# Key and value columns of w_in loaded ahead of its query columns, gate slabs an iteration later

## The diff under test

The host stores w_in's columns in another order: keys and values of both mixers first (1280 columns, KV), then the queries (1024). The load of each slice is split in two; the key and value halves come among slabs 3 to 7 and the query halves later, into buffers of their own where needed, and their casts stand at the ends of iterations 0 and 1. Gate slabs 8 to 11 move from iterations 0, 1, 2, 3 to 1, 2, 3, 3. The loads of g1 and g2 rows wait for the last query cast. The memset of vaug moves behind the first casts. Apart from the loading, the second half of the transposed tile pair of iteration 5 is taken by ScalarE instead of VectorE, and in every iteration mixer B's output square and its roots stand between the copy and the square of chunk 2.

```diff
-            load_win(0)
+            load_keys(0)
             load_x(1)
+            load_keys(1)
             for q in range(3, 8):
                 load_slab(q)
-                load_win(q - 2)
-            load_win(6)
-            load_win(7)
+                load_keys(q - 1)
+            load_keys(7)
+            load_rope(0)
             e.dma_start(out=gA[:]...)
-            load_rope(0)
+            load_x(2)
+            for i in range(4):
+                load_queries(i)
             load_rope(1)
             e.dma_start(out=gB[:], in_=gainsB_d).then_inc(d_gB, 16)
-            load_x(2)
+            load_slab(8)
             load_x(3)
+            for i in range(4, 8):
+                load_queries(i)
             e.dma_start(out=esink[:], ...)
-            load_slab(8)
             load_slab(9)
             load_slab(10)
-            sp.wait_ge(s_cast[7], 1)
-            e.dma_start(out=g1_bc[:], ...)
-            e.dma_start(out=g2_bc[:], ...)
             for it in range(LAST):
...
-                if 0 <= it <= 4:
-                    load_slab(11 + it)
+                if 1 <= it <= 5:
+                    load_slab(10 + it)
+                if it == 2:
+                    sp.wait_ge(s_castq[7], 1)
+                    e.dma_start(out=g1_bc[:], ...)
+                    e.dma_start(out=g2_bc[:], ...)
...
 # GpSimd
-            pool.wait_ge(s_cast[0], 1)
             e.memset(vcaug[:], 1.0).then_inc(s_vone, 1)
-            e.memset(vaug[:], 1.0).then_inc(s_vone, 1)
...
+                if it == 0:
+                    pool.wait_ge(s_castk[0], 1)
+                    pool.wait_ge(s_castq[0], 1)
+                    e.memset(vaug[:], 1.0).then_inc(s_vone, 1)
...
 # TensorE
-                c0 = (0, 512, 768, 1280, 1792)[c]
+                c0 = (1280, 0, 1792, 256, 768)[c]
...
-                    pe.wait_ge(s_cast[k], 1)
+                    pe.wait_ge((s_castq if c in (0, 2) else s_castk)[k], 1)
...
-                    if it < 4:
+                    for q in {1: (8,), 2: (9,), 3: (10, 11)}.get(it, ()):
                         pe.wait_ge(s_srep, 1)
                         pe.wait_ge(s_row, 1)
-                        slab(8 + it, pss[0], srep)
+                        slab(q, pss[0], srep)
...
 # ScalarE: in take_chunk, between the copy and its square
+                if then is not None:
+                    then()
...
+                def squares():
+                    if 0 <= m < NT:
+                        o_square_b(m)
+                    roots1(it + 3, 0 if x + 2 < NX else 1, 2 if 0 <= m < NT else 1)
                 if 2 <= x < NX:
-                    take_chunk(x, 2)
-                if 0 <= m < NT:
-                    o_square_b(m)
-                roots1(it + 3, 0 if x + 2 < NX else 1, 2 if 0 <= m < NT else 1)
+                    take_chunk(x, 2, squares)
+                else:
+                    squares()
...
-                if it in (1, 3):
+                if it in (1, 3, 5):
                     take_xnT((it + 1) // 2)
+                if it < 2:
+                    cast_q(4 * it)
+                    cast_q(4 * it + 2)
...
+            def cast_q(i):
+                act.wait_ge(d_wq[i], 16)
+                e.copy(w_in[:, i, KV:INC], wfq[i]).then_inc(s_castq[i], 1)
...
 # VectorE
-                if it % 2 and 5 <= it < NX - 1:
+                if it % 2 and 7 <= it < NX - 1:
                     take_xnT((it + 1) // 2, 1)
...
+                    if it < 2:
+                        cast_q(4 * it + 1)
+                        cast_q(4 * it + 3)
```

More of the change, by code:

```diff
@@ L17 @@
 INC = 2304
+KV = 1280
 FH = 2816
@@ L327, in build @@
     wf = [sb("vals", "wf0", [128, INC]), sb("keys", "wf1", [128, INC]), sb("keys", "wf2", [128, INC]), sb("wout", "wf3", [128, INC]),
-          sb("xpath", "wf4", [128, INC]), sb("xpath", "wf5", [128, INC]),
+          sb("xpath", "wf4", [128, KV]), sb("xpath", "wf5", [128, KV]),
           nc.alloc_sbuf_tensor_at("t_wf6", [128, INC], F32, offset=region["scores"][0] + RP * 2048)]
     wf.append(nc.alloc_sbuf_tensor_at("t_wf7", [128, INC], F32, offset=region["wout"][1]))
-    again("vals", "keys", "wout")
+    wfk = [w[:, 0:KV] for w in wf]
+    wfq = [wf[i][:, KV:INC] if i not in (4, 5) else None for i in range(8)]
+    wfq[4] = sb("keys", "wf4q", [128, INC - KV])[:]
+    wfq[5] = sb("res", "wf5q", [128, INC - KV])[:]
+    again("vals", "keys", "wout", "res")
     qT = sb("keys", "qT", [128, RQ, 8, 128], BF16)
@@ L334, in build @@
     kTa = sb("keys", "kTa", [128, RK, 128], BF16)
+    region["keys"][1] = region["keys"][0] + 22528
     kcTb = sb("keys", "kcTb", [128, 4, CTX], BF16)
@@ L390, in build @@
         d_wf = [sem("d_wf%d" % i) for i in range(8)]
-        s_cast = [sem("s_cast%d" % i) for i in range(8)]
+        d_wq = [sem("d_wq%d" % i) for i in range(8)]
+        s_castk = [sem("s_castk%d" % i) for i in range(8)]
+        s_castq = [sem("s_castq%d" % i) for i in range(8)]
         d_maskA = sem("d_maskA")
@@ L473, in load_xres @@
                 sp.wait_ge(d_xs, 16 * m)
+                sp.wait_ge(s_castq[5], 1)
                 sp.wait_ge(s_x2sq, m)
@@ L487, in load_xin, with load_keys, load_queries @@
                 e.dma_start(out=xin[t % 2][:], in_=xs_d[t * 128:(t + 1) * 128, :]).then_inc(d_xin[t % 2], 16)
-            def load_win(i):
-                e.dma_start(out=wf[i][:], in_=win_d[i * 128:(i + 1) * 128, :]).then_inc(d_wf[i], 16)
+            def load_keys(i):
+                e.dma_start(out=wfk[i], in_=win_d[i * 128:(i + 1) * 128, 0:KV]).then_inc(d_wf[i], 16)
+            def load_queries(i):
+                e.dma_start(out=wfq[i], in_=win_d[i * 128:(i + 1) * 128, KV:INC]).then_inc(d_wq[i], 16)
             e.dma_start(out=cTs[:], in_=cT_d).then_inc(d_cT, 16)
@@ L498, in sp_program @@
             e.dma_start(out=cols[:], in_=cols_d).then_inc(d_cols, 16)
-            load_win(0)
+            load_keys(0)
             load_x(1)
+            load_keys(1)
             for q in range(3, 8):
                 load_slab(q)
-                load_win(q - 2)
-            load_win(6)
-            load_win(7)
+                load_keys(q - 1)
+            load_keys(7)
+            load_rope(0)
             e.dma_start(out=gA[:].rearrange("p a b d -> p (a b d)"), in_=gainsA_d.partition_broadcast(128)).then_inc(d_gA, 16)
-            load_rope(0)
+            load_x(2)
+            for i in range(4):
+                load_queries(i)
             load_rope(1)
             e.dma_start(out=gB[:], in_=gainsB_d).then_inc(d_gB, 16)
-            load_x(2)
+            load_slab(8)
             load_x(3)
+            for i in range(4, 8):
+                load_queries(i)
             e.dma_start(out=esink[:], in_=sink_d.partition_broadcast(128)).then_inc(d_sink, 16)
-            load_slab(8)
             load_slab(9)
             load_slab(10)
-            sp.wait_ge(s_cast[7], 1)
-            e.dma_start(out=g1_bc[:], in_=bmod_d[:, 2 * D:3 * D].partition_broadcast(128)).then_inc(d_g1, 16)
-            e.dma_start(out=g2_bc[:], in_=bmod_d[:, 5 * D:6 * D].partition_broadcast(128)).then_inc(d_g2, 16)
             for it in range(LAST):
@@ L527, in sp_program @@
                     load_rope(it + 2)
-                if 0 <= it <= 4:
-                    load_slab(11 + it)
+                if 1 <= it <= 5:
+                    load_slab(10 + it)
+                if it == 2:
+                    sp.wait_ge(s_castq[7], 1)
+                    e.dma_start(out=g1_bc[:], in_=bmod_d[:, 2 * D:3 * D].partition_broadcast(128)).then_inc(d_g1, 16)
+                    e.dma_start(out=g2_bc[:], in_=bmod_d[:, 5 * D:6 * D].partition_broadcast(128)).then_inc(d_g2, 16)
                 if 8 <= it < 18:
@@ L583, in load_bias @@
                         pool.wait_ge(s_col, 1)
-                        pool.wait_ge(s_cast[6], 1)
+                        pool.wait_ge(s_castq[6], 1)
                     elif j < VERSIONS[v - 1][1]:
@@ L965, in roots2, with take_chunk @@
                 e.activation(rs2[:, c0:c1], ln2[:, c0:c1], AF.Exp, scale=-0.5).then_inc(s_rs2, 1)
-            def take_chunk(x, c):
+            def take_chunk(x, c, then=None):
                 src = banks6[TURN["chunk", x, c]]
@@ L975, in take_chunk @@
                 if c in (1, 4):
-                    act.wait_ge(s_vone, 3)
+                    act.wait_ge(s_vone, 2 if x < 2 else 3)
                     if x >= 2 + RKV:
@@ L1001, in take_xnT @@
                 act.wait_ge(s_mod1, 3)
-                if p == 2:
-                    act.wait_ge(s_C, c_count(1, 4))
+                if p >= 2:
+                    act.wait_ge(s_C, c_count(2 * p - 3, 4))
                 for i in range(4):
@@ L1108, in cast @@
                 act.wait_ge(d_wf[i], 16)
-                e.copy(w_in[:, i, :], wf[i][:]).then_inc(s_cast[i], 1)
+                e.copy(w_in[:, i, 0:KV], wfk[i]).then_inc(s_castk[i], 1)
+            def cast_q(i):
+                act.wait_ge(d_wq[i], 16)
```

(15 more changed lines are left out.)

## What the kernel has to compute

```python
mod = silu(c) @ w_mod + b_mod              # w_mod 1024 x 6144: sh1, sc1, g1, sh2, sc2, g2
h   = rms_norm(x) * (1 + sc1) + sh1        # hc for the context with silu(c_ctx)
q_a, k_a, v_a, q_b, k_b, v_b = split(h @ w_in, [512, 128, 128, 512, 512, 512])   # w_in 1024 x 2304
q, k = rms_norm per head of 64; rotary on q_a, k_a
o_a = window attention (|i-j| <= 128, 8 heads on 2 key heads, sink) + all context keys
o_b = 2-D neighbourhood attention (8 x 16 window, position bias) + all context keys
x   = x + g1 * (concat(rms_norm(o_a), rms_norm(o_b)) @ w_out)
h2  = rms_norm(x) * (1 + sc2) + sh2
out = x + g2 * ((silu(h2 @ w_gate) * (h2 @ w_up)) @ w_down)      # hidden 2816
```

## Where the time went without the edit

| what | value |
|---|---|
| median of 3 runs | 1893.67 us (1893.59 to 1895.09) |
| the profiled execution | 1893.82 us, span 1892.3 us on the slowest core (1879.5 to 1892.3) |
| TensorE busy | 1719.2 us, 91% |
| VectorE busy | 932.1 us, 49% |
| ScalarE busy | 795.0 us, 42% |
| DMA | 169.11 MB, mean 89 GB/s |
| TensorE busy, 0 to 20 us and 20 to 40 us | 9.71 and 10.07 us |
| TensorE busy, 600 to 850 us | 219.83 us |

### Profiler output for the unedited kernel

One profiled execution on the slowest core, in us unless ns is written; L12 is line 12 of the kernel. 1 busy time (PEld: TensorE's weight loads), 2 busy tenths in 40 slices (PEclk: granted clock), 3 DMA queues, 4 the chain that ended last, 5 costly groups with the idle time before them and its releaser, 6 DMA issues.

```text
span 1892.3 us, 34416 instructions; the slowest of 8 cores (1879.5 to 1892.3 us)
## 1 busy us (share of the span) xinstructions
PE 1719.2 (91%) x12538; PEld 849.3 (45%) x12538; DVE 932.1 (49%) x1673; ACT 795.0 (42%) x1356; POOL 64.6 (3%) x81
## 2 busy tenths in 40 slices
PE   5796788888888888887699999999999999999999
PEld 2443444444444444444444444444444444444444
DVE  1266788868867777776533233232323333333222
ACT  2366778867768877877732010110101101011010
POOL 1000000000000000000110000000000000000000
PEclk8898999999999999998799999999999999999999
DMA  9854433323124321119883301203011030210201
GB/s 286 284 147 103 110 104 115 116 70 115 71 71 107 91 71 59 49 59 169 167 165 81 111 24 64 70 1 123 12 67 67 1 123 12 78 56 12 78 1 67
DMA packets 61476, 169.11 MB, mean 89 GB/s; under 512 B 5504, under 2 KB 22528, under 8 KB 60288
## 3 DMA queue, kind: packets, MB, share of 16 engines
q1 hardware_dynamic: 42752, 144.04, 22.0%
q0 software_dynamic: 18560, 22.87, 8.3%
HBM read 156.21 MB, written 33.55 MB: 100 GB/s over the span
## 4 chain that ended last, share of the span: by engine, by line
PE 63%; ACT 11%; issue 10%; DVE 10%; DMA 4%; SPq 1%; DVEq 0%; ACTq 0%; POOLq 0%
PE p_po L929 16%; PE p_pss L911 16%; PE p_pss L906 16%; ACT t_P L1133 5%; PE p_fb L742 5%; PE p_fb L707 4%; PE p_po L854 2%; DMA t_stage<-w_mod 2%; PE p_pss L663 1%; DVE t_P L1241 1%; PE p_pss L827 1%; ACT t_raw L992 1%; DVE t_T L1187 1%; ACT t_junk L1024 1%; DVE t_xnT L1172 1%
## 5 line engine op out<-in xcount | busy, mean ns | idle before, releaser
L1148 ACT ACTIVATE t_sg<-p_pss 128x512 f32<-128x512 f32 x176 | 105.1, 597 | 779.9 <-PE p_pss L906 764.5
L1133 ACT ACTIVATE t_P<-p_pss 128x1024 bf16<-128x1024 f32 x378 | 380.0, 1018 | 114.8 <-PE p_pss L833 56.5
L911 PE MATMUL p_pss<-t_xn2T,t_wu 128*128 128x512 bf16 x1408 | 334.2, 380 | 4.2 <-DVE t_actT L1492 4.2
L906 PE MATMUL p_pss<-t_xn2T,t_wg 128*128 128x512 bf16 x1408 | 332.6, 379 | 0.0
L1492 DVE TENSOR_TENSOR t_actT<-p_pss,t_sg 128x512 bf16<-128x512 f32 x176 | 121.7, 692 | 409.8 <-PE p_pss L911 403.3
L929 PE MATMUL p_po<-t_wd,t_actT 128*128 128x512 bf16 x1408 | 305.2, 379 | 0.0
L707 PE MATMUL p_fb<-t_w_in_bf,t_xnT 128*128 128x512 bf16 (+1 forms) x1168 | 267.4, 364 | 3.0 <-ACT t_raw L992 1.3
L911 PEld LDWEIGHTS p_pss<-t_xn2T,t_wu 128*128 128x128 bf16 x1408 | 138.0, 98 | 171.5 <-issue 6.3
L929 PEld LDWEIGHTS p_po<-t_wd,t_actT 128*128 128x128 bf16 x1408 | 137.7, 98 | 166.1
L906 PEld LDWEIGHTS p_pss<-t_xn2T,t_wg 128*128 128x128 bf16 x1408 | 136.5, 98 | 159.1
L1503 DVE TENSOR_TENSOR t_tmp<-p_po,t_g_bc 128x512 f32<-128x512 f32 x64 | 44.3, 692 | 212.5 <-PE p_po L929 212.5
(11 more groups left out here) (149 smaller groups left out, 1503.7 us busy)
## 6 DMA issues: line engine op xcount, KB each, us to landing
t_stage<-w_mod SPq DMA_DIRECT2D x24, 1024.0 KB, 9.3
t_xt<-x SPq DMA_DIRECT2D x32, 512.0 KB, 4.2
t_xres<-x SPq DMA_DIRECT2D x32, 512.0 KB, 3.5
xs_scratch<-t_xres SPq DMA_DIRECT2D x32, 512.0 KB, 2.6
t_xin<-xs_scratch SPq DMA_DIRECT2D x32, 512.0 KB, 4.4
t_xrs<-xs_scratch SPq DMA_DIRECT2D x32, 512.0 KB, 3.7
out<-t_xrs SPq DMA_DIRECT2D x32, 512.0 KB, 2.6
t_wf<-w_in SPq DMA_DIRECT2D x8, 1152.0 KB, 20.8
```

What stands on the lines that cost most here:

```text
L906: mm = e.matmul(pg[J % 2], wg[g][:, k, jj * 128:(jj + 1) * 128], xn2T[blk % 2][:, k, :], start=(k == 0), stop=(k == 7))
L911: mm = e.matmul(pu[J % 2], wu[g][:, k, jj * 128:(jj + 1) * 128], xn2T[blk % 2][:, k, :], start=(k == 0), stop=(k == 7))
L1133: e.activation(P[:, G % RP, :], pss[G % 2][:], AF.Exp).then_inc(s_P, 1)
L1148: e.activation(sg[:], pg[J % 2], AF.Silu).then_inc(s_sg, 1)
```

## A guess before measuring

Transfers were taken to bound the first 110 us, the part the change acts on. From 1893.7 us, 8 for the start, 1 for the transpose and 2 for the output square gave 1882.7; forecast 1882.5 us, range 1874 to 1889.5.

## Measured

New time over old: 0.9936, so faster.

The changed kernel took 1881.36 and 1884.65 us, against 1893.59 to 1897.09 us in four runs of the kernel before: ratio 0.9936, 95% interval 0.9919 to 0.9953, so about 12 us less. In a later series the same kernel had the ratio 0.9924, 0.9910 to 0.9939.

What follows compares the result with a forecast made beforehand.

Steps and rivals of the forecast that it cites:

- The start: First 110 us: 1.97 MB less ahead of slab 7 brings the first projection 6 us sooner; 8 us counted in all.
- The gate slabs one iteration later: Slab 8 leaves iteration 0, iteration 2 begins about 3.7 us sooner; paid for in iteration 3, so half counted.
- The third transpose's half on ScalarE: Between 110 and 200 us: moving the second half to ScalarE shortens the 6.3 us wait for t_xnT; 1 us counted.
- The output square between copy and square: Mixer B's scale comes one 0.63 us square sooner; 13.1 us of merge-transpose waits mostly become other waits; 2 us counted.
- The other side: Late query columns or iteration 3 gate slabs delay VectorE's g1 row; start's gain lost, casts cost 2.4 us: 1896 us.

## Review

### Why the prediction was right in its time and wrong in two of its steps

The forecast was 1882.5 us (1874 to 1889.5), and the change took 1881.4 and 1884.7 us, ratio 0.9936 (0.9919 to 0.9953) to the kernel before. The change has two causes of about the same size. w_in's query columns no longer stand ahead of the eight slabs that the first projection needs: the loading alone made the mean of the cores' spans 6.2 us shorter. And ScalarE reaches one exponential per iteration 0.19 us sooner: the output square's new place alone made it 6.6 us shorter, and with that time taken away again the kernel took 4.6 us more.

That the sum came out is in part luck. It had 8 us for the start, 1 us for the transpose and 2 us for the output square. The runs gave 6.2 us, some 1.4 to 2 us and 6.6 us: one term too large by about 2 us, another too small by more than 4.

The start. I said that the first projection hangs on slab 7 and that the bytes queued ahead of slab 7 set its time, 1.97 MB less at 326 GB/s, 6 us. The step held, and at that point it was small: on the mean of the eight cores slab 7's matmuls started at 52.7 us instead of 60.2, the first projection at 62.6 instead of 71.7. With 2.1 MB of query columns put back ahead of slab 7, and nothing else changed, slab 7 started at 60.6 us and the first exponential came at 148.0 us. On the same chip two kernels with the change's loading had slab 7 at 54.8 and 52.9 us, and a kernel with the loading of before had its first exponential at 148.4 us. The gain over the kernel before fell to 5.0 us in the mean of the cores' spans, less than the output square is worth alone (6.6 us, same chip). So the order of the bytes is the start's cause, and the shorter casts and the later gate slabs are not. The Trainium skill, in "DMA: Bandwidth & Descriptors", section "Queues, rings and completion order", says that each DMA engine takes the descriptors that one issuing engine has queued in ring order; this trace agrees, since the order of issue alone moved slab 7 by 5.8 to 7.7 us. What the estimate left out was the clock: before, on core 4, TensorE stood idle 3.90 us ahead of slab 7, and its eight matmuls took 5.31 us at a mean granted clock of 0.69; after, on the same core, it stood idle 0.53 us, and they took 3.67 us at 1.00. On the mean of the cores that is 4.71 us against 3.67, 1 us of the 9.1 us at the first projection. I forecast 8 us for the start and 1 us for the transpose below, and 9.3 us were there at the first exponential; of the loading's share, though, 6.2 us reached the end where it was run by itself.

The gate slabs one iteration later. I counted about 2 us for them, as half a slab of 3.7 us, within the 8 us of the start, because VectorE and ScalarE were to set the pace of iteration 3 and TensorE to have room for the second slab. The size was near, the reason was wrong. With the slabs put back to iterations 0 to 3 iteration 2 did start 5 us later (85.7 us instead of 80.7), since slab 8 then had to be waited for as well. But iteration 3 took 14.0 us instead of 17.4, and TensorE was idle for at most 0.9 us of it in either kernel: it had no room, and the moved slab was paid for there nearly in full. 1.8 us were left at the first exponential, and the kernel's ratio was 0.9920 (0.9884 to 0.9955), no worse than the 0.9924 and 0.9936 of the change. The runs can't tell that share from zero.

The third transpose's half on ScalarE. 1 us was counted. TensorE's longest wait for it fell from 6.3 to 3.1 us, all its waits for it from 6.2 to 4.2 us (mean of the cores, 110 to 200 us), and they were 6.6 us with the move undone; from iteration 2 to the first exponential it then took 58.4 us instead of 56.5. About 2 us at that point; what of it reaches the end was not run by itself.

The output square between copy and square. Here the step failed, in size and in reason. I said that it brings the scale of mixer B forward by 0.63 us, that TensorE's 13.1 us of waits for it would mostly turn into others, and counted 2 us. Alone, the new order took 1893.0 us against 1898.6 us for the kernel before, ratio 0.9956 (0.9923 to 0.9988), and the attention's stretch, from the first exponential to the first FFN matmul, was 797.1 us on the mean of the cores; without it, the rest of the change left that stretch at 802.5 us. The gain is ScalarE's own time. The square of chunk 2 reads what the copy just ahead of it writes: it started 0.68 us after the copy's start, where the output square, which reads something else, starts 0.48 us after it. The 0.2 us are saved in each iteration, and the next exponential comes that much sooner (2.57 to 2.38 us from copy to exponential, median of all iterations and cores); in one iteration of the kernel before, at 423 us on core 4, VectorE and TensorE had waited 2.47 and 1.59 us for it. Times the 27 iterations with a chunk 2 and an output square that is 5.1 us. With the square cut in pieces so that the exponential again came 2.57 us after the copy while the roots stayed early, the kernel took 1886.9 us against 1882.3 us for the change in the same series, 4.6 us more, and the stretch was 803.3 us against 799.2.

The earlier scale by itself brought little, if anything. TensorE's waits for mixer B's scaled output, 200 to 800 us on the mean of the cores, were 13.8 us before, 12.4 us in the change, 14.6 us with the scale early and the exponential late, and 14.7 us with both late: they go with the exponential. The rows of the kernel before could have shown it, since the scale was ready 1.62 us before VectorE came to use it (median); VectorE first had a mask to do that waits for the exponential. The kernel with the early scale and the late exponential was 9.3 us faster than the kernel before in the mean of the spans, and the loading alone 6.2 us, on another chip. The 3.1 us between them hold the transpose's half, so 1 to 2 us are left for the scale; likewise the new order alone gave 6.6 us, and taking ScalarE's time back cost 4.6. Both are no more than what two series differ by: the change itself gained 11.9 us of such means in the first execution and 14.2 in the later series.

The Trainium skill, in "ScalarE: Activation LUTs", section "What ACT_TABLE_LOAD costs", says that back-to-back ACTIVATEs overlap by about 93 ns. The trace agrees for neighbours that don't depend on one another (the output square starts 0.11 us before the copy's end), and shows the overlap lost where the second reads the first: the square starts 0.09 us after the copy's end.

The other side, a start whose gain is handed back by late query columns, did not come, but by little: on all eight cores of the profiled execution the last query cast ended 0.15 to 0.6 us after iteration 2 had begun (81.7 and 81.1 us on the slowest core), and TensorE did not wait for it.

Not foreseen was 1.4 us more in the FFN (first FFN matmul to the end 939.7 us before, 941.1 us after, means of the cores). In one execution of each of the six later runs, the changed kernel among them, the same stretch took 939.9 to 941.6 us, with no pattern by what was changed; whether it is anything but the difference between executions stays open.

### What to carry to other kernels

At a start bound by transfers, look for the load that the first useful matmul hangs on and count the bytes issued ahead of it; the part of a weight that is needed later belongs behind it, and a tensor can be split by columns for that. In a steady state in which ScalarE's exponentials are waited for, look at neighbours of which the second reads the first's result, and put something independent between them: 0.2 us each time is 5 us over 27 iterations. Read a reordering by what it does to the next instruction of the chain, not only by what it brings forward: an input that comes sooner is worth something only if its reader was waiting for it, and not standing behind another instruction of its own engine. And before work is moved into a later iteration, look whether the engine that does it is ever idle there.

### What the runs showed of the hardware

The same loads, issued in the same order on all eight cores, do not land at the same time: before, slab 7's matmuls started at 54.9 us on core 0 and at 62.7 us on core 2, after at 50.0 to 54.9 us. Core 0, where slab 7 moved from 54.9 to 53.5 us, gained nothing in its span, and core 4, where it moved from 62.5 to 54.1 us, gained 20.9 us; the mean of the cores gained 11.9 us and the slowest core 12.6 us.

A TensorE that is kept waiting mostly pays twice. On core 4 the eight matmuls of slab 7 took 3.67 us after 0.53 us of idle time, 5.31 us after 3.90 us and 6.69 us after 5.61 us (changed kernel, kernel before, query columns ahead), at a mean granted clock of 1.00, 0.69 and 0.55; and where the query columns stood ahead of slab 7 the granted clock of core 4 was 0.69 from 60 to 80 us, against 0.91 in the changed kernel, a mean of time spent at full speed (2.4 GHz) and at half of it (1.2 GHz). The last wait alone doesn't decide it: in the kernel before slab 6 took 6.65 us on core 1 after 1.39 us of idle time, and in the changed kernel slab 7 took 3.67 us on core 2 after 2.85 us.

A dependent pair on ScalarE costs 0.2 us more than an independent one (0.68 us against 0.48 us from start to start behind a copy of 128x512), and cutting a square of 512 columns into 128, 128 and 256 cost the same again: 0.70 us to the next exponential instead of 0.52.
